# Sliding-attention values stored through SyncE's queue, part of the output stage's inputs loaded earlier, and GpSimd's weight splits put ahead of its gate products

## The chip, the cores and the metric

The kernel runs on one core of one Trainium2 chip. The metric is the time of one execution on the device in microseconds, from the first instruction to the last. TensorE is written PE (its weight loads PEld), VectorE DVE, ScalarE ACT, GpSimd POOL, and SyncE SP; "SPq" in a row is an instruction of SP that starts a DMA.

## The reference

One layer of a hybrid streaming encoder, 4096 tokens, width 1024, all in float32.

```python
proj = x @ w_in[i]
aq, ak, av, ag, bq, bk, bv, bg = jnp.split(proj, split_at, axis=-1)
ya = chunk_relbias_attention(...)          # 8 heads, own chunk of 64 and 8 before it, learned bias
ya = ya * jax.nn.silu(ag)
qb, kbh = partial_rope(bq...), partial_rope(bk...)
yb = sliding_window_sink_gqa(qb, kbh, bv..., sinks[i])   # 8 query heads, 2 key heads, window 128, sinks
yb = yb * jax.nn.silu(bg)
mix = jnp.concatenate([ya, yb], axis=-1) @ w_out[i]
h = DN_ALPHA * x + mix
h = h + jax.nn.sigmoid(h @ w_ple_gate[i]) * (p[i] @ w_ple_proj[i])
x = layer_norm(h, ln_g[i], ln_b[i])
```

## The kernel before

The program has five stages: the input projection, the chunked attention A (8 heads), the sliding attention B, the output projection, and the gate product with the LayerNorm. Every large product takes its float32 operands as two parts, hi and lo (`hi` is the operand rounded to fp32r, `lo` the rest), and adds three products. The two projections and the gate product use a Strassen-like scheme of 7 block products instead of 8. Intermediate results go through DRAM: `ya_d` and `yb_d` (attention values, not yet divided by the softmax sums), `r_d` (the reciprocals of those sums), `g_d` (the gates), `mix_d` (the output projection).

Each engine has its own instruction list, written out by hand in the order in which it runs; the engines meet only through semaphores. The change touches the border between attention B and the output projection.

**Attention B.** A loop `for step in range(B_ALL + B_DRAIN)`, with `B_ALL` = 64 units and 9 steps of drain, stands in the lists of PE, DVE, ACT and SP. A unit is four chunks of one query pair; two units make a double (`d`, 32 of them). At step s, PE scores unit s; DVE takes the maxima and writes the small `b_shift` tile (L1942), ACT takes the exponentials (`prob_b`, L1392) one step later, PE transposes them, ACT and DVE split them (`ptb_hi` L1399, `ptb_lo` L1912), and PE multiplies by the values six steps after the scores. At step 8 + 2d ACT and DVE each copy one half of double d from PSUM to `y_b` (L1406, L1934). `y_b` holds four doubles, so the copy of d waits until the store of d - 4 has landed (`by_stored`). The store to `yb_d` is `store_yb(d)` (L1019), a DMA started by POOL. SP meanwhile loads queries, keys and values of the next of four groups (`GROUP` = 16 steps) with `load_bq`, `load_bk`, `load_bv`, and near the end the first weight blocks.

**Output projection.** Tokens go in 16 pairs (`C_PAIRS`) of 256. For pair p, SP loads `yin` (`load_y`: `ya_d` L853 into rows 0 to 3, `yb_d` L854 into rows 4 to 7), `g_c` (`load_g`, L857) and `r_c` (`load_r`, L862: each row of reciprocals broadcast to 64 partitions, two DMAs). POOL's `y_gate(p)` multiplies: gates by reciprocals (L1089), `yin` by reciprocals (L1093), the upper half by the gates (L1097), six instructions of 128x512 in all. DVE (`token_sum`, `block_lo`) and ACT (`block_hi`) then make the seven token blocks of the pair, and PE runs seven block products. The weights come in seven blocks too: SP loads them (`load_w_block`, L848), and POOL splits blocks 0 and 1 (`w_pool_hi` L1073, `w_pool_lo` L1080, one instruction of 128x2048 each), ACT and DVE the others. DVE's `part_sum` (L2025) adds the parts into `mst`, which has one buffer of two halves; `store_mix` (L867) stores it, and the next pair's first two `part_sum` wait for that (`mix_stored`).

Before the first block product PE also transposes the last sums of attention B (`b_recip_transpose(1, 5)`, L2382), which wait for DVE's `b_recip` (L1899, L1901) in step 70, behind the last copy of `y_b` in DVE's list.

Of the kernel before, what the change touches and what calls it, by code (L numbers as in the profile page):

```python
# [15 lines left out]
P = 128  # L16
# [192 lines left out]
def build(nc, x_blocks, x, pT, pos, w_blocks, w_values, rel_rev, sinks, w_out, w_gate, w_ple, ln_g, ln_b, rope_const, out):  # L209
# [4 lines left out]
    with ctx:  # L214
# [353 lines left out]
        def _(sp):  # L568
# [280 lines left out]

            def load_y(p):  # L850
                cols = slice(p * PT, p * PT + PT)
                done = yin_loaded[p % 3]
                sp.dma_start(yin[p % 3][:, 0:KH, :], ya_d[:, :, :, cols].rearrange("k h d t -> (h d) k t")).then_inc(done, 16)  # L853
                sp.dma_start(yin[p % 3][:, KH:KT, :], yb_d[:, cols].rearrange("(k p) t -> p k t", p=P)).then_inc(done, 16)  # L854
# [5 lines left out]
            def load_r(p):  # L860
                for hd in range(2):
                    sp.dma_start(r_c[p % 2][hd * HEAD:hd * HEAD + HEAD, :, :],  # L862
                                 r_d[:, hd, p * PT:p * PT + PT].unsqueeze(0).to_broadcast([HEAD, KT, PT])
                                 ).then_inc(r_loaded[p % 2], 16)

# [4 lines left out]
            for step in range(B_ALL + B_DRAIN):  # L870
# [13 lines left out]
                if step == 3 * GROUP + 1:  # L884
# [5 lines left out]
                    load_w_block(0, 1)  # L890
                if step == 3 * GROUP + 6:
                    store_recip_b(0)
                if step == 3 * GROUP + 9:
# [41 lines left out]
            for p in range(C_PAIRS):  # L935
# [26 lines left out]
                store_mix(p, 0)  # L962

# [21 lines left out]
        def _(pool):  # L985
# [27 lines left out]

            def store_yb(d):
                pair, s, i = b_unit(2 * d)
                t0 = s * B_HALF + 4 * i * CHUNK
# [1524 lines left out]
```

## Time and profile before

| | us |
|---|---|
| median of three runs | 2508.59 (2503.12 to 2510.26) |
| the profiled execution's own time | 2506.6 |
| its span | 2504.8 |
| attention B to the first output product | about 1558 to 1730 |
| output projection | about 1730 to 2055 |

| engine | busy us | share of the span |
|---|---|---|
| PE | 2385.0 | 95% |
| PEld | 2086.3 | 83% |
| DVE | 1884.9 | 75% |
| ACT | 1332.8 | 53% |
| POOL | 787.0 | 31% |

The busy shares are averages over stages with different limits. In the page's slices of 62.6 us PE is at 0.9 nearly everywhere; the slices from 1628 to 1816 us read 9, 6, 7, and the DMA engines' 8, 8, 8. Of that stretch the rows below tell more.

### The profile page before, as it was taken

How to read it: one execution, taken by the hardware profiler on the slowest of the kernel's cores; microseconds unless marked ns; L12 is line 12 of the kernel's file. 1: busy time of each engine (PE TensorE's matmuls, PEld its weight loads, DVE VectorE, ACT ScalarE, POOL GpSimd, SP SyncE). 2: the span in 40 equal slices, each digit the busy share in tenths (PEclk: the TensorE clock that was granted, in tenths of full speed). 3: DMA queues.
4: the chain of work that ended last, by engine and by line, in shares of the span. 5: the costliest groups of instructions: out<-in, count | busy, mean ns of one | idle time of the engine just before them, and what ended most of it. 6: DMA issues, size and time to landing. Idle time of an engine off the chain costs nothing.

```text
span 2504.8 us, 38217 instructions
## 1 busy us (share of the span) xinstructions
PE 2385.0 (95%) x13236; PEld 2086.3 (83%) x13236; DVE 1884.9 (75%) x3376; ACT 1332.8 (53%) x2704; POOL 787.0 (31%) x781
## 2 busy tenths in 40 slices
PE   6999999999999999989999998996799999999996
PEld 4778987898889788989999998985688788888885
DVE  8888688959885989568888886788567757666664
ACT  4343443434342434358888887995233346656553
POOL 1100000000000000016667654115655415777776
PEclk9999999999999999989999999998899999999998
DMA  3655355444645374587776755888888565454441
GB/s 130 209 157 161 113 192 166 120 183 143 193 127 186 114 210 118 165 279 226 225 225 223 240 166 173 296 274 220 202 201 183 159 226 169 118 142 124 129 128 55
DMA packets 288941, 442.86 MB, mean 177 GB/s; under 512 B 83552, under 2 KB 178928, under 8 KB 281968
## 3 DMA queue, kind: packets, MB, share of 16 engines
q1 hardware_dynamic: 275536, 396.63, 52.1%
q0 software_dynamic: 13216, 43.81, 6.9%
q8 instruction: 107, 1.75, 0.3%
q14 instruction: 82, 0.67, 0.1%
HBM read 288.57 MB, written 152.84 MB: 176 GB/s over the span
## 4 chain that ended last, share of the span: by engine, by line
PE 48%; DVE 23%; issue 15%; DMA 7%; ACT 5%; POOL 1%; SPq 1%; DVEq 0%; POOLq 0%; ACTq 0%
PE psum L2196 38%; PE psum L2199 9%; DVE pt_lo L1873 7%; DVE snap L1649 3%; ACT prob_b L1392 3%; DVE wop_lo L1601 2%; DMA qk_d<-stage_out 1%; DMA r_c<-r_d 1%; DVE stage_out L1666 1%; PE psum L2445 1%; DVE w_raw L1595 1%; DVE xt_lo L1608 1%; DVE small L1857 1%; DVE prob L1857 1%; DVE xs_lo_b L1608 1%
## 5 line engine op out<-in xcount | busy, mean ns | idle before, releaser
L1026 POOL DMA_DIRECT2D wt_in<-in_w_out x16 | 11.4, 717 | 985.2 <-SPq L814 985.2
L2196 PE MATMUL psum<-w_piece,blk_hi 128*128 128x512 f32 x1024 | 317.3, 391 | 1.1 <-DVE blk_lo L2005 1.0
L2199 PE MATMUL psum<-w_piece,blk_hi 128*128 128x512 f32 x768 | 241.0, 395 | 16.9 <-DVE mst L2025 13.7
L1857 DVE CUSTOM_DVE_ANT_0 prob<-psum,bias 128x640 f32<-128x640 f32 (+4 forms) x256 | 199.2, 778 | 74.8 <-issue 74.2
L1211 ACT ACTIVATE wop_hi<-w_raw 128x512 fp32r<-128x512 f32 x272 | 165.3, 622 | 140.5 <-DVE w_raw L1595 106.6
L1340 ACT ACTIVATE prob<-prob,small 128x640 f32<-128x640 f32 (+4 forms) x256 | 203.9, 797 | 61.8 <-DVE small L1857 61.8
L2196 PEld LDWEIGHTS psum<-w_piece,blk_hi 128*128 128x128 f32 x1024 | 193.2, 189 | 42.2 <-DVE blk_lo L2005 1.4
L2196 PE MATMUL psum<-xs_lo_b,wop_hi 128*128 128x512 f32 x528 | 206.8, 392 | 0.0
L1873 DVE TENSOR_TENSOR pt_lo<-psum,pt_hi 128x640 fp32r<-128x640 f32 (+4 forms) x256 | 199.2, 778 | 4.2 <-ACT pt_hi L1349 4.2
L2196 PE MATMUL psum<-w_piece,blk_lo 128*128 128x512 f32 x512 | 200.2, 391 | 0.0
L2196 PE MATMUL psum<-xt_hi,wop_hi 128*128 128x512 f32 x480 | 188.5, 393 | 9.3 <-DVE wop_lo L1601 6.5
L1601 DVE TENSOR_TENSOR wop_lo<-w_raw,wop_hi 128x512 fp32r<-128x512 f32 x272 | 184.5, 685 | 6.9 <-ACT wop_hi L1211 6.8
L2196 PE MATMUL psum<-xt_hi,wop_lo 128*128 128x512 f32 x480 | 187.4, 391 | 0.0
L2196 PE MATMUL psum<-xt_lo,wop_hi 128*128 128x512 f32 x480 | 187.4, 390 | 0.0
L2199 PEld LDWEIGHTS psum<-w_piece,blk_hi 128*128 128x128 f32 x768 | 143.0, 189 | 50.5 <-DVE blk_lo L2005 17.6
L2274 PE MATMUL psum<-ident,prob 128*128 128x128 f32 x1200 | 179.9, 279 | 0.3 <-DVE pt_lo L1873 0.3
L2196 PE MATMUL psum<-pt_hi,av 128*128 128x256 f32 x720 | 170.4, 265 | 0.3 <-DVE pt_lo L1873 0.3
L1349 ACT ACTIVATE pt_hi<-psum 128x640 fp32r<-128x640 f32 (+4 forms) x256 | 168.1, 657 | 3.5 <-PE psum L2274 3.4
L2196 PE MATMUL psum<-pt_lo,av 128*128 128x256 f32 x720 | 168.8, 281 | 0.0
L1649 DVE TENSOR_TENSOR snap<-snap,psum 128x512 f32<-128x512 f32 x240 | 163.2, 681 | 3.2 <-PE psum L2196 1.6
L2196 PE MATMUL psum<-xs_hi_a,wop_hi 128*128 128x512 f32 x352 | 140.9, 400 | 23.5 <-DVE wop_lo L1601 11.2
L2199 PE MATMUL psum<-w_piece,blk_lo 128*128 128x512 f32 x384 | 150.4, 392 | 0.0
(238 smaller groups left out, 6718.1 us busy)
## 6 DMA issues: line engine op xcount, KB each, us to landing
w_raw<-in_w_blocks SPq DMA_DIRECT2D x152, 256.0 KB, 4.3
qk_d<-stage_out SPq DMA_DIRECT2D x72, 512.0 KB, 4.2
v_d<-stage_out SPq DMA_DIRECT2D x64, 320.0 KB, 2.3
bq_d<-stage_out SPq DMA_DIRECT2D x64, 256.0 KB, 4.0
g_d<-stage_out SPq DMA_DIRECT2D x64, 256.0 KB, 2.3
bq<-bq_d SPq DMA_DIRECT2D x32, 512.0 KB, 5.6
r_c<-r_d SPq DMA_DIRECT2D x32, 512.0 KB, 14.9
mix_d<-mst SPq DMA_DIRECT2D x32, 512.0 KB, 3.2
```

The source lines that it names most:

```text
L1211: act.activation(wop_hi[:, n % W_RING, :, :], a22(a) if i == 6 else w_raw[:, i, :, :], ACT.Copy).then_inc(w_hi_done, 1)
L1340: act.activation(prob[:, r, NBW - n * P:NBW], prob[:, r, NBW - n * P:NBW], ACT.Exp, bias=a_low(r), scale=-1.0, accum_out=a_sum[:, s, t:t + ...
L1349: act.activation(pt_hi[:, (t // 2) % PT_SLOTS, e + BAND - n:e + BAND, e * P:e * P + P], src.rearrange("p (j q) -> p j q", q=P), ACT.Copy). ...
L1392: last = act.activation(prob_b[:, q, c, lo:P], psum[:, u % 2, c * P + lo:c * P + P], ACT.Exp, bias=b_shift[:, col + c:col + c + 1], scale= ...
L1601: dve.tensor_tensor(wop_lo[:, n % W_RING, :, :], raw, wop_hi[:, n % W_RING, :, :].bitcast(f32), ALU.subtract).then_inc(w_split, 1)
L1608: dve.tensor_tensor(x_lo[name][:, kh, :], x_raw(g, name)[:, kh, :], x_hi[name][:, kh, :].bitcast(f32), ALU.subtract).then_inc(x_split, 1)
L1649: dve.tensor_tensor(dst, x0, x1, ALU.add).then_inc(sum_done, 1)
L1857: dve.tensor_tensor_reduce(out=prob[:, r, NBW - n * P:NBW].rearrange("p (a b) -> p a b", a=2), in0=psum[:, 0:2, 0:n * P // 2], in1=bias[:, ...
L1873: dve.tensor_tensor(pt_lo[at], src.rearrange("p (j q) -> p j q", q=P), pt_hi[at].bitcast(f32), ALU.subtract).then_inc(probsT_split, 1)
L2196: return pe.matmul(dst, lhs, rhs, start=start, stop=stop)
L2199: return pe.matmul(dst, lhs, rhs, start=False, stop=stop, skip_group_check=True)
L2274: last = pe.transpose(psum[:, b, (j % 4) * P:(j % 4) * P + P], prob[:, t % RING, NBW - (n - j) * P:NBW - (n - j - 1) * P], ident[:, :])
```

## The change

SP's list: `store_yb` moves from POOL to SP. It stands at the end of each odd step from 9 on, so store d comes one step after the copy of d. `load_y` and `load_r` are cut in two, so that the rows of attention A (`ya_d`, reciprocals 0 to 3) can be loaded alone; for pairs 0 and 1 these rows and the gates are loaded at step 16, the rows of attention B at step 57. Behind the attention, pair 2's loads stand before the last reciprocals' store and wait for `y_ready` 1. In the loop over pairs, `load_g` and `load_r` of pair p + 4 move from before the two `store_mix` of pair p to behind them.

POOL's list: the 32 stores leave it, the two weight splits stand first, then the gate products of all pairs. ACT and DVE: the blocks 0 and 1 of pair 0, which stood within steps 69 and 70, stand behind the loop (ACT's block 0 before, block 1 behind its copy of the last reciprocals).

```diff
@@ sync
+            def load_ya(p): ...    # yin rows 0 to KH from ya_d
+            def load_yb(p): ...    # yin rows KH to KT from yb_d
             def load_y(p):
-                cols = slice(p * PT, p * PT + PT)
-                done = yin_loaded[p % 3]
-                sp.dma_start(yin[p % 3][:, 0:KH, :], ya_d[...]).then_inc(done, 16)
-                sp.dma_start(yin[p % 3][:, KH:KT, :], yb_d[...]).then_inc(done, 16)
+                load_ya(p)
+                load_yb(p)
-            def load_r(p):
+            def load_r(p, rows=slice(0, KT)):
                 for hd in range(2):
-                    sp.dma_start(r_c[p % 2][hd * HEAD:hd * HEAD + HEAD, :, :], ...
+                    sp.dma_start(r_c[p % 2][hd * HEAD:hd * HEAD + HEAD, rows, :], ...
+            def store_yb(d):
+                ...
+                sp.wait_ge(by_copied, d + 1)
+                sp.wait_ge(by_half_copied, d + 1)
+                sp.dma_start(yb_d[...], y_b[y_rows(d), d % 2, :, :]).then_inc(by_stored[d % 4], 16)
@@ sync, loop over steps
+                if step == GROUP:
+                    sp.wait_ge(wt_stored, 16 * 16)
+                    sp.wait_ge(recip_stored, 16)
+                    for p in range(2):
+                        load_ya(p)
+                        load_g(p)
+                        load_r(p, slice(0, KH))
                 if step == 3 * GROUP + 9:
                     for stored in by_stored:
                         sp.wait_ge(stored, 16 * (3 * B_UNITS // 4))
-                    sp.wait_ge(recip_stored, 16)
                     sp.wait_ge(brecip_stored, 16 * 4)
-                    load_y(0)
-                    load_g(0)
-                    load_r(0)
-                if step == 3 * GROUP + 10:
-                    load_y(1)
-                    load_g(1)
-                    load_r(1)
+                    for p in range(2):
+                        load_yb(p)
+                        load_r(p, slice(KH, KT))
                 if step == B_ALL:
                     sp.wait_ge(bscores_done, B_ALL)
                     for b in (3, 4, 5):
                         load_w_block(0, b)
+                if step % 2 == 1 and step >= 9:
+                    store_yb((step - 9) // 2)
             sp.wait_ge(bvalues_done, B_DOUBLES)
             load_w_block(0, 6)
+            sp.wait_ge(y_ready, 1)
+            load_g(2)
+            load_r(2)
+            load_y(2)
             store_recip_b(1)
-            load_y(2)
-            for p in range(2, 4):
-                sp.wait_ge(y_ready, p - 1)
-                load_g(p)
-                load_r(p)
+            sp.wait_ge(y_ready, 2)
+            load_g(3)
+            load_r(3)
@@ sync, loop over pairs
                 if p + 3 < C_PAIRS:
                     load_y(p + 3)
-                if p + 4 < C_PAIRS:
-                    sp.wait_ge(y_ready, p + 3)
-                    load_g(p + 4)
-                    load_r(p + 4)
                 ...
                 store_mix(p, 0)
+                if p + 4 < C_PAIRS:
+                    sp.wait_ge(y_ready, p + 3)
+                    load_g(p + 4)
+                    load_r(p + 4)
@@ gpsimd
-                pool.wait_ge(r_loaded[p % 2], 32 * (p // 2 + 1))
+                pool.wait_ge(r_loaded[p % 2], 32 * (p // 2 + 2))
-            for d in range(B_DOUBLES):
-                store_yb(d)
-                if d == B_DOUBLES - 8:
-                    w_pool_hi(0)
-                ...
-            for p in range(2, C_PAIRS):
+            for b in W_BY_POOL[0]:
+                w_pool_hi(b)
+                w_pool_lo(0, b)
+            for p in range(C_PAIRS):
                 y_gate(p)
```

POOL's list at the end of attention B. Before; `yb_d<-y_b` are the stores, `w_piece` the two parts of a weight block, `g_c` and `yin` the six gate products of a pair:

```order
L1019 DMA yb_d<-y_b 64x4x256 [waits by_half_copied,by_copied] x25
L1073 CAST w_piece<-w_in_piece 128x2048 [waits cw_loaded0]
L1019 DMA yb_d<-y_b 64x4x256 [waits by_half_copied,by_copied]
L1080 TENSOR_TENSOR w_piece<-w_in_piece,w_piece 128x2048 [waits cw_pool_hi]
L1019 DMA yb_d<-y_b 64x4x256 [waits by_half_copied,by_copied]
L1089 TENSOR_TENSOR g_c<-g_c,r_c 128x512 [waits r_loaded0,g_loaded0]
L1089 TENSOR_TENSOR g_c<-g_c,r_c 128x512
L1093 TENSOR_TENSOR yin<-yin,r_c 128x512 [waits yin_loaded0]
L1093 TENSOR_TENSOR yin<-yin,r_c 128x512
L1097 TENSOR_TENSOR yin<-yin,g_c 128x512 [waits g_scaled]
L1097 TENSOR_TENSOR yin<-yin,g_c 128x512
L1019 DMA yb_d<-y_b 64x4x256 [waits by_half_copied,by_copied]
```

And now:

```order
L1085 CAST w_piece<-w_in_piece 128x2048 [waits cw_loaded0]
L1092 TENSOR_TENSOR w_piece<-w_in_piece,w_piece 128x2048 [waits cw_pool_hi]
L1085 CAST w_piece<-w_in_piece 128x2048 [waits cw_loaded1]
L1092 TENSOR_TENSOR w_piece<-w_in_piece,w_piece 128x2048 [waits cw_pool_hi]
L1101 TENSOR_TENSOR g_c<-g_c,r_c 128x512 [waits r_loaded0,g_loaded0]
L1101 TENSOR_TENSOR g_c<-g_c,r_c 128x512
L1105 TENSOR_TENSOR yin<-yin,r_c 128x512 [waits yin_loaded0]
```

In between the stores stood every other instruction of POOL; now none does, and both splits wait only for their block.

SP's list, new, around step 16 (`bk`, `bq` keys and queries of the next group):

```order
L739 DMA bq<-bq_d 128x1x1024
L852 DMA yin<-ya_d 128x4x256 [waits recip_stored,wt_stored]
L863 DMA g_c<-g_d 128x4x256
L868 DMA r_c<-r_d 64x4x256 x2
L852 DMA yin<-ya_d 128x4x256
L863 DMA g_c<-g_d 128x4x256
L868 DMA r_c<-r_d 64x4x256 x2
L753 DMA bk_hi<-qk_d 128x1x2048
L877 DMA yb_d<-y_b 64x4x256 [waits by_half_copied,by_copied]
L753 DMA bk_lo<-qk_d 128x1x2048
L739 DMA bq<-bq_d 128x1x1024 [waits bscores_done]
L877 DMA yb_d<-y_b 64x4x256 [waits by_half_copied,by_copied]
```

The eight loads between the first `bq` and `bk_hi` are new there, 3 MB together, and the stores of `y_b` stand behind them in the same list.

SP's list in the loop over pairs, before and then now, for one pair:

```order
L853 DMA yin<-ya_d 128x4x256 [waits blk_split]
L854 DMA yin<-yb_d 128x4x256
L857 DMA g_c<-g_d 128x4x256 [waits y_ready]
L862 DMA r_c<-r_d 64x8x256 x2
L867 DMA mix_d<-mst 128x1024 [waits part_summed] x2
```

```order
L852 DMA yin<-ya_d 128x4x256 [waits blk_split]
L856 DMA yin<-yb_d 128x4x256
L881 DMA mix_d<-mst 128x1024 [waits part_summed] x2
L863 DMA g_c<-g_d 128x4x256 [waits y_ready]
L868 DMA r_c<-r_d 64x8x256 x2
```

The wait for `y_ready` no longer stands ahead of the stores of `mst`.

## Rows read from the trace of the kernel before

**Rows 1.** Attention B by windows: stretch, length, busy PE, PEld, DVE, ACT, POOL, clock, DMA share, GB/s.
```profile
1570.00:1730.00 160.00, 134.06 (x1099) 126.45 (x1098) 128.24 (x224) 137.73 (x586) 43.83 (x44) 0.93 0.86 266
```

**Rows 2.** Waits of PE, 1700 to 2060: total us, times, longest.
```profile
PE psum L2382 <- DVE b_sum L1901: 14.8, 1, 14.8
PE psum L2199 <- DVE mst L2025: 13.7, 7, 11.8
```

**Rows 3.** Chain that ended last, 1690 to 1785: start us, us, what.
```profile
1689.51 17.29 DMA r_c<-r_d
...
1714.38 13.15 DMA yb_d<-y_b
...
1728.34 0.58 DVE b_sum L1899
1728.94 0.96 DVE b_sum L1901
...
1769.29 13.71 DMA mix_d<-mst
```

**Rows 4.** Timeline of PE (first output product) and ACT (sinks): start us, us, instruction.
```profile
1730.17 1.19 PE L2196 MATMUL psum<-w_piece,blk_hi 128*128 128x512 f32 x2
...
1715.75 0.95 ACT L1370 ACTIVATE b_shift<-b_shift,sink_sb 128x32 f32<-128x32 f32 x4
```

**Rows 5.** Timeline of POOL, 1645 to 1715.
```profile
1645.95 0.64 POOL L1019 DMA_DIRECT2D yb_d<-y_b  x1 [4.11 <-ACT y_b L1406]
...
1663.39 0.63 POOL L1019 DMA_DIRECT2D yb_d<-y_b  x1 [4.09 <-ACT y_b L1406]
...
1687.87 1.91 POOL L1073 CAST w_piece<-w_in_piece 128x2048 fp32r<-128x2048 f32 x1
...
1693.49 4.54 POOL L1080 TENSOR_TENSOR w_piece<-w_in_piece,w_piece 128x2048 fp32r<-128x2048 f32 x1
...
1706.94 2.52 POOL L1089 TENSOR_TENSOR g_c<-g_c,r_c 128x512 f32<-128x512 f32 x2 [5.05 <-DMA r_c<-r_d]
```

**Rows 6.** Timeline of DVE, 1685 to 1784.
```profile
1685.76 0.67 DVE L1934 COPY y_b<-psum 64x512 f32<-64x512 f32 x1
...
1687.86 1.96 DVE L1942 TENSOR_SCALAR b_shift<-small,sink_sb 128x4 f32<-128x4 f32 x1
...
1693.28 4.78 DVE L1942 TENSOR_SCALAR b_shift<-small,sink_sb 128x4 f32<-128x4 f32 x1
...
1705.84 0.68 DVE L1934 COPY y_b<-psum 64x512 f32<-64x512 f32 x1
...
1708.00 0.25 DVE L1942 TENSOR_SCALAR b_shift<-small,sink_sb 128x4 f32<-128x4 f32 x1
...
1727.62 0.68 DVE L1934 COPY y_b<-psum 64x512 f32<-64x512 f32 x1 [5.23 <-DMA yb_d<-y_b]
...
1738.90 0.68 DVE L2005 TENSOR_TENSOR blk_lo<-yin,blk_hi 128x512 fp32r<-128x512 f32 x1
...
1761.31 0.68 DVE L2025 TENSOR_TENSOR mst<-u,psum 128x512 f32<-128x512 f32 x1
...
1783.02 0.69 DVE L2025 TENSOR_TENSOR mst<-s,psum 128x512 f32<-128x512 f32 x1 [11.95 <-DMA mix_d<-mst]
```

**Rows 7.** Windows of the first pairs, columns as in Rows 1.
```profile
1785.05:1790.32 5.27, 5.27 (x13) 4.16 (x14) 2.35 (x4) 1.15 (x2) 1.68 (x2) 0.53 0.95 147
1795.79:1798.50 2.71, 2.71 (x14) 2.24 (x13) 0.69 (x1) 0.63 (x1) 0.00 (x0) 1.00 0.98 328
```

**Rows 8.** DMA issues of 1686.7 to 1688.3 (SP) and 1597.8 to 1599 (POOL): KB, us to landing.
```profile
g_c<-g_d SPq DMA_DIRECT2D x1, 512.0 KB, 8.4
...
yb_d<-y_b POOLq DMA_DIRECT2D x1, 256.0 KB, 7.1
```

**Rows 9.** Timeline of SP.
```profile
1687.88 0.51 SPq L857 DMA_DIRECT2D g_c<-g_d  x1
...
1767.51 4.07 SPq L867 DMA_DIRECT2D mix_d<-mst  x2
```

More of the change, by code:

```diff
@@ L848, in load_w_block, with load_ya, load_yb @@
                 sp.dma_start(w_in_block(b), src).then_inc(cw_loaded[b], 16)
+            def load_ya(p):
+                cols = slice(p * PT, p * PT + PT)
+                sp.dma_start(yin[p % 3][:, 0:KH, :], ya_d[:, :, :, cols].rearrange("k h d t -> (h d) k t")).then_inc(yin_loaded[p % 3], 16)
+            def load_yb(p):
+                cols = slice(p * PT, p * PT + PT)
+                sp.dma_start(yin[p % 3][:, KH:KT, :], yb_d[:, cols].rearrange("(k p) t -> p k t", p=P)).then_inc(yin_loaded[p % 3], 16)
             def load_y(p):
-                cols = slice(p * PT, p * PT + PT)
-                done = yin_loaded[p % 3]
-                sp.dma_start(yin[p % 3][:, 0:KH, :], ya_d[:, :, :, cols].rearrange("k h d t -> (h d) k t")).then_inc(done, 16)
-                sp.dma_start(yin[p % 3][:, KH:KT, :], yb_d[:, cols].rearrange("(k p) t -> p k t", p=P)).then_inc(done, 16)
+                load_ya(p)
+                load_yb(p)
             def load_g(p):
@@ L858, in load_g @@
                              ).then_inc(g_loaded[p % 2], 16)
-            def load_r(p):
+            def load_r(p, rows=slice(0, KT)):
                 for hd in range(2):
-                    sp.dma_start(r_c[p % 2][hd * HEAD:hd * HEAD + HEAD, :, :],
-                                 r_d[:, hd, p * PT:p * PT + PT].unsqueeze(0).to_broadcast([HEAD, KT, PT])
+                    sp.dma_start(r_c[p % 2][hd * HEAD:hd * HEAD + HEAD, rows, :],
+                                 r_d[rows, hd, p * PT:p * PT + PT].unsqueeze(0).to_broadcast([HEAD, rows.stop - rows.start, PT])
                                  ).then_inc(r_loaded[p % 2], 16)
+            def store_yb(d):
+                pair, s, i = b_unit(2 * d)
+                t0 = s * B_HALF + 4 * i * CHUNK
+                sp.wait_ge(by_copied, d + 1)
+                sp.wait_ge(by_half_copied, d + 1)
+                sp.dma_start(yb_d[pair * P:pair * P + 4 * HEAD, t0:t0 + 4 * CHUNK].rearrange("(h d) t -> d h t", d=HEAD),
+                             y_b[y_rows(d), d % 2, :, :]).then_inc(by_stored[d % 4], 16)
             def store_mix(p, r):
@@ L1012, in _ @@
                                ).then_inc(bias_stored, 16)
-            def store_yb(d):
-                pair, s, i = b_unit(2 * d)
-                t0 = s * B_HALF + 4 * i * CHUNK
-                pool.wait_ge(by_copied, d + 1)
-                pool.wait_ge(by_half_copied, d + 1)
-                pool.dma_start(yb_d[pair * P:pair * P + 4 * HEAD, t0:t0 + 4 * CHUNK].rearrange("(h d) t -> d h t", d=HEAD),
-                             y_b[y_rows(d), d % 2, :, :]).then_inc(by_stored[d % 4], 16)
             def load_weights(m, k, c):
@@ L1476, in _ @@
                     w_block_hi(0, 2)
-                if step == B_ALL + 5:
-                    block_hi(0, 0)
-                if step == B_ALL + 6:
-                    block_hi(0, 1)
+            block_hi(0, 0)
             b_recip_copy(1)
+            block_hi(0, 1)
             block_hi(0, 2)
@@ L2081, in _ @@
                 b_step(step)
-                if step == B_ALL + 5:
-                    token_sum(0, 0)
-                    block_lo(0, 0)
-                if step == B_ALL + 6:
-                    token_sum(0, 1)
-                    block_lo(0, 1)
+            token_sum(0, 0)
+            block_lo(0, 0)
+            token_sum(0, 1)
+            block_lo(0, 1)
             token_sum(0, 3)
```

9 lines of the change are left out of this document (removed).

## The prediction

> **What bounds the kernel now.** I read the page first. PE is busy for 95% of the span, so only stretches in which it stands still can give time back; the slices show two, between 1690 and 1800 us, where the DMA share is high too. Then PE's waits of that stretch: two long ones, 14.8 us for the transpose of the last sums and 11.8 us for `mst` [rows 2]. Then the chain, to see what stood behind each.
>
> The first gap ends at the first output product, 1730.17 [rows 4]: the transpose ahead of it followed the reciprocals, done at 1728.94 + 0.96 = 1729.9 [rows 3], so 14.8 us of waiting began near 1715.1, when the last value product was done. DVE stood still until 1727.62 in its last copy of `y_b`, which waited for a store [rows 6]; that store was started by POOL only at 1714.38 and took 13.15 us [rows 3], because POOL had first done the gate products of pair 0, which themselves waited for `r_c` [rows 5].
>
> The second gap: DVE was ready at 1783.02 - 11.95 = 1771.1 to write `mst`, and waited until 1783.0 for the store of pair 0's [rows 6]. SP started that store at 1767.51 [rows 9], for in its list a wait for the gate product of pair 2 stood ahead; it landed at 1783.0 [rows 3].
>
> The attention itself: over 160 us ACT is busy 137.7, DVE 128.2, the DMA engines 0.86 [rows 1]. The store rows give its pace: 1645.95 to 1663.39, 17.44 us for four doubles, 4.36 each [rows 5].
>
> **The change part by part.** Six terms; minus is a gain.
>
> *a. The last copy of `y_b`.* With the stores on SP, double 27's store no longer stands behind POOL's gate products. The copy can follow the last values at 1715.1, and be done before the sinks. ACT's sink terms end at 1715.75 + 0.95 = 1716.7 [rows 4]; DVE's `b_recip` takes 0.58 + 0.96 [rows 3], to 1718.2; `token_sum` and `block_lo` of block 0, now behind it, take 0.68 each [rows 6], to 1719.6. PE starts at about 1719.8, not 1730.2: **-10.4 us**, if the attention ends when it did.
>
> *b. The splits of weight blocks 0 and 1.* Beside POOL's CAST of 1.91 us and subtraction of 4.54 us [rows 5], DVE's `b_shift`, at best 0.25 us, took 1.96 and 4.78 us [rows 6], and ACT cannot start its exponentials before it. The price: from the copy of `y_b` at 1685.76 to the third after it, at 1705.84 [rows 6], are 20.1 us, and three doubles take 13.1 at 4.36: 7.0 us. Before, only block 0 paid it; block 1's split lay in the first gap and cost nothing. That cover is gone: both now lie in the attention. They are no longer started right after a store, that is right after a copy, which put each of the four instructions just ahead of a `b_shift`, so a split may cost less; I take 5 each: 10 - 7 = **+3 us**, between -7 (both hidden) and +7 (7 each).
>
> *c. The gate products of pairs 0 and 1.* Their inputs land earlier (below), so up to twelve instructions of 2.52 / 2 = 1.26 us [rows 5] fall into the last 8 steps. The one `b_shift` beside such a product took 0.25 us, no longer [rows 6]; the two beside the splits were held to the end of POOL's instruction. Seven steps, about half a product each if they hit: 7 x 0.63 = 4.4, less some slack of DVE: **+3 us**, between 0 and 7 x 1.26 = 9.
>
> The Trainium skill ("SBUF — State Buffer", section "SBUF: two separate sides") says that GpSimd and VectorE share a port pair as an exclusive lock held for a whole instruction. The splits' rows agree. By that rule the gate products too would hold `b_shift`, and term c would be near its upper half.
>
> *d. 3 MB of loads at step 16 (about 1594 us), and stores behind them.* Price of an `r_c` load: `g_c` landed at 1687.88 + 8.4 = 1696.3 [rows 8, 9], `r_c` at 1689.51 + 17.29 = 1706.8 [rows 3], so its 1 MB took 10.5 us. The halves for two pairs are again 1 MB. `ya_d` and `g_d`, 2 MB, take 6 to 7 us at the rate of the stage's better stretches, some 300 GB/s (266 is its mean [rows 1]). Together 17 us of transfers, put into a stage whose DMA engines have 14% free. `store_yb(4)` stands behind them and 1 MB of keys: at about 1594 + 2 + 17 + 4 + 1 it lands at 1618 to 1619, where it took 7.1 us before [rows 8]. Copy 8 needs it four doubles, 17.4 us, after copy 4, near 1615. So it waits 3 to 4 us, copy 9 perhaps one more; later stores find the backlog worn off. SP's own issue time costs nothing: the keys are needed 14 steps (30 us) later. **+5 us**, between 0 and 17 (nothing absorbed).
> The second burst (`yb_d`, upper `r_c`, 2 MB at step 57) lies where 5 MB lay before. Store 24 behind it lands about 17 us later, just when copy 28 needs it: nothing, with up to 8 in the rival below.
>
> *e. The wait for `mst`.* `store_mix` of pair 0 is now issued as soon as its last sum exists, at 1761.31 + 0.68 = 1762.0 [rows 6], 32 us after the first product, and not 37 [rows 9]. Ahead of it are pair 3's `r_c` and `yin`, loaded earlier than before by the 17 us of term d. I let it land within 5 us, at 37; DVE wants it at 1771.1 - 1730.2 = 41. PE's wait of 11.8 us goes: **-11.8**, between -11.8 and 0. What is late next is nothing near: pair 4's `g_c` and `r_c`, issued one store later than before, have over 10 us to spare.
>
> *f. The clock.* After that gap PE ran 13 products in 5.27 us at a granted 0.53, later 14 in 2.71 at 1.00 [rows 7], so 1.2 instead of 2.4 GHz after it had stood still. Without the gap: **-2.6**. After the first gap PE starts slow either way (it still waits some 4.6 us), so nothing there.
>
> The moves within ACT's and DVE's lists cost nothing more than term a holds; pairs 2 to 15 run as before.
>
> Sum: -10.4 + 3 + 3 + 5 - 11.8 - 2.6 = **-13.8 us**. The profiled execution took 2506.6 us, which gives 2492.8; the median shown is 2508.6, 2.0 above it, which gives 2494.8. I state 2495. With b, c and d all at their lower or all at their upper ends it would be 2477 or 2517.
>
> **The rivals.**
>
> *R1, the attention absorbs all* (b, c, d near zero). For it: the DMA engines have gaps, and `b_shift` was quick beside a gate product. Against: ACT has little slack, the splits did hold `b_shift`. -10.4 - 14.4 = -24.8: 2484 us.
>
> *R2, the second gap stays.* The mix store still comes late, now behind the broadcast `r_c` of pair 3 in the same queue, or pair 2's gates become late. For it: `r_c` took 17.29 us to land in a full queue. Against: w blocks 3 to 5 are loaded before instead of behind. Then e and f are zero and -10.4 + 11 = +0.6: 2509 us, no change.
>
> *R3, slower: the stores of `y_b` starve in SP's queue.* One mechanism: what SP issues is served in order, so each store stands behind loads that POOL's own queue let it pass (7.1 us beside 2 MB of keys). It decides from the point at which a store lands more than 17.4 us after its copy, and stays so: 17 us at the first burst (nothing absorbed), 8 at the second, half of e and f lost through the same backlog. -10.4 + 3 + 3 + 17 + 8 - 7.2 = +13.4: 2522 us. Against: the DMA share is under 1, and a standing attention asks for no loads, so the backlog shrinks.
> The Trainium skill ("DMA: Bandwidth & Descriptors", section "Queues, rings and completion order") says that each DMA engine serves the queue rows in turn, packet by packet. By that rule a store in POOL's row has a share at once, and in SP's row none until what is ahead is done; no row here shows a store in SP's row in this stage.
>
> *R4, the change doesn't do what it says:* POOL runs the splits first but `y_ready` still comes last, since `r_c` lands late. The gap would end with the gates of pair 0; at 1706.8 + 7.5 they were ready before 1715 even before, so I give it no chance of its own.
>
> **How the numbers follow.** The forecast has 0.50, R1 0.18, R2 0.20, R3 0.12. The forecast's own range is 2488 to 2502. To hold 8 in 10 the range goes from a little below R1 to a little above R2: 2481 to 2513. A difference under 0.3%, 7.5 us, can't be told from none. Faster: 0.44 of the forecast, 0.18, 0.02 of R2: 0.64. Same: 0.06 + 0.15 + 0.03 of R3 = 0.24. Slower: 0.03 + 0.09 = 0.12.
>
> **What the profile after would show.** a: the last `y_b` copy waits for no DMA, and PE's wait at the transpose is 3 to 5 us. b: two pairs of long `b_shift` near 1675 and 1690. c: `b_shift` of 0.5 to 1.5 us during gate products. d: DVE or ACT waits for `yb_d<-y_b` at copies 8 and 9, 3 to 5 us in all; none there is R1, over 10 is R3. e: no wait of PE for `mst` over 3 us, the mix store landing under 10 us. f: a granted clock of 1.00 from the fortieth us of the projection on. The prediction is wrong if the attention grows by over 20 us, or if PE stands still for another 10 us before pair 3.

## The result, and the profile after

| | before | after |
|---|---|---|
| median of 5 runs | 2508.59 us (2503.12 to 2511.89) | 2492.70 us (2492.22 to 2493.89) |
| span of the profiled execution | 2504.8 | 2491.4 |
| ratio after to before | | 0.9943, 95% interval 0.993 to 0.9956 |

The change makes the kernel 15.9 us faster by the medians; by the ratio's interval it is 11 to 18 us. The forecast was 2495.

PE's waits, 1540 to 2060 us, that is from the end of attention A to the end of the output projection; us in total, times, longest:

```profile
PE psum L2356 <- DVE ptb_lo L1912: 11.7, 6, 5.2
...
PE psum L2197 <- DVE blk_lo L2005: 4.5, 1, 4.5
PE psum L2380 <- DVE b_sum L1901: 3.0, 1, 3.0
PE psum L2197 <- DVE mst L2025: 2.3, 3, 1.2
```

The transpose now waits 3.0 us instead of 14.8, and `mst` costs 2.3 instead of 13.7 [rows 2]. Two waits are new: 5.2 us within the attention, and 4.5 us for `blk_lo`.

DVE around its copies of `y_b`: first near the loads of step 16, then at the end of the attention; start, length, and in brackets the idle time ahead:

```profile
1608.25 0.68 DVE L1934 COPY y_b<-psum 64x512 f32<-64x512 f32 x1
1618.45 0.68 DVE L1934 COPY y_b<-psum 64x512 f32<-64x512 f32 x1 [5.63 <-DMA yb_d<-y_b]
...
1683.86 0.69 DVE L1934 COPY y_b<-psum 64x512 f32<-64x512 f32 x1
1684.57 2.79 DVE L1942 TENSOR_SCALAR b_shift<-small,sink_sb 128x4 f32<-128x4 f32 x1
...
1692.41 1.75 DVE L1942 TENSOR_SCALAR b_shift<-small,sink_sb 128x4 f32<-128x4 f32 x1
...
1695.43 3.37 DVE L1942 TENSOR_SCALAR b_shift<-small,sink_sb 128x4 f32<-128x4 f32 x1
...
1705.59 0.67 DVE L1934 COPY y_b<-psum 64x512 f32<-64x512 f32 x1
...
1712.52 1.25 DVE L1942 TENSOR_SCALAR b_shift<-small,sink_sb 128x4 f32<-128x4 f32 x1
...
1725.31 0.68 DVE L1934 COPY y_b<-psum 64x512 f32<-64x512 f32 x1 [0.93 <-PE psum L2194]
1726.82 0.29 DVE L1899 TENSOR_TENSOR b_sum<-b_sum,b_shift 128x128 f32<-128x128 f32 x1 [0.82 <-ACT b_shift L1372]
```

The last copy waits for no store any more, where it stood for 5.23 us behind one [rows 6]. But copy 8, at 1618.45, now waits 5.63 us for a store, and the three long `b_shift` of 1684 to 1699 lie beside POOL's two splits, each ending with the POOL instruction beside it (1684.57 + 2.79 = 1687.36, and 1682.79 + 4.55 = 1687.34). POOL:

```profile
1682.79 4.55 POOL L1092 TENSOR_TENSOR w_piece<-w_in_piece,w_piece 128x2048 fp32r<-128x2048 f32 x1
1692.24 1.89 POOL L1085 CAST w_piece<-w_in_piece 128x2048 fp32r<-128x2048 f32 x1 [4.90 <-DMA w_in_piece<-wt_d]
1694.21 4.56 POOL L1092 TENSOR_TENSOR w_piece<-w_in_piece,w_piece 128x2048 fp32r<-128x2048 f32 x1
...
1705.02 2.53 POOL L1101 TENSOR_TENSOR g_c<-g_c,r_c 128x512 f32<-128x512 f32 x2 [6.25 <-DMA r_c<-r_d]
1707.52 2.52 POOL L1105 TENSOR_TENSOR yin<-yin,r_c 128x512 f32<-128x512 f32 x2
...
1717.44 2.50 POOL L1109 TENSOR_TENSOR yin<-yin,g_c 128x512 f32<-128x512 f32 x2
```

The last three rows are gate products of pairs 0 and 1, which ran from 1705 to 1720, all within the attention; a single one takes 1.25 us, and `b_shift` at 1712.52 was held for just that. Before, the second pair's ran at 1725 us and later.

PE at the first output product and at the new wait, then windows of the first new wait (PE standing, then back at the lower clock), of the second, and of the whole projection (columns as in [rows 1]):

```profile
1728.24 0.30 PE L2380 MATMUL psum<-ident,b_sum 128*128 128x128 f32 x1 [2.97 <-DVE b_sum L1901]
1729.29 1.22 PE L2194 MATMUL psum<-w_piece,blk_hi 128*128 128x512 f32 x2 [0.75 <-DVE blk_lo L2005]
...
1753.17 1.22 PE L2197 MATMUL psum<-w_piece,blk_hi 128*128 128x512 f32 x2 [4.51 <-DVE blk_lo L2005]
```

```profile
1615.00:1620.00 5.00, 0.00 (x0) 0.03 (x1) 1.55 (x4) 1.29 (x5) 0.00 (x0) 0.64 1.02 415
1620.00:1625.00 5.00, 5.00 (x24) 4.83 (x25) 3.39 (x7) 4.30 (x21) 0.00 (x0) 0.50 1.04 404
...
1750.00:1760.00 10.00, 6.83 (x24) 5.50 (x25) 7.45 (x8) 1.79 (x3) 7.14 (x5) 0.83 0.90 132
...
1729.20:2034.30 305.10, 296.73 (x1284) 242.31 (x1285) 198.18 (x240) 105.98 (x164) 125.45 (x87) 0.99 0.82 193
```

The first product starts at 1729.29, against 1730.17 [rows 4]. So nearly all of the gain lies behind it: the same products, from the first one of pair 0 to the first transpose of `h`, took 305.1 us. The same window before:

```profile
1730.10:2047.70 317.60, 299.78 (x1285) 243.42 (x1286) 213.75 (x239) 105.97 (x164) 137.40 (x92) 0.97 0.75 187
```

PE's idle time fell from 17.8 to 8.4 us, its busy time by 3.0 us for the same products (the mean granted clock rose from 0.97 to 0.99). What follows took 457.1 us in both. SP's list shows both causes, of the late store 4 and of the earlier store of `mst`:

```profile
1600.17 4.91 SPq L868 DMA_DIRECT2D r_c<-r_d  x2
1605.12 0.76 SPq L753 DMA_DIRECT2D bk_hi<-qk_d  x1
1605.98 0.59 SPq L877 DMA_DIRECT2D yb_d<-y_b  x1
...
1733.20 3.00 SPq L856 DMA_DIRECT2D yin<-yb_d  x1
1736.25 9.10 SPq L838 DMA_DIRECT2D r_d<-recipb_t  x4
...
1761.82 2.33 SPq L881 DMA_DIRECT2D mix_d<-mst  x2
1764.19 0.50 SPq L863 DMA_DIRECT2D g_c<-g_d  x1
```

Store 4 is issued at 1605.98, 12 us after the first of the eight new loads, since SP itself stood while issuing them (4.91 us for two), and it took 12.4 us more to land, against 7.1 [rows 8]. The store of pair 0's sums goes out at 1761.82, 0.03 us after its last sum (1761.11 + 0.68), and ahead of pair 4's loads. It landed 8.7 us later, 41.2 us after the first product, where the forecast had 37; DVE's first `mst` of the next pair came only at 1772.84, as PE had meanwhile stood 4.5 us for `blk_lo`. Before, the store went out at 1767.51 and took 14 [rows 3, 9].

### The profile page after: what moved, and what is told of

Its sections match the earlier page's. It is cut to its first block, busy times and chain, and to the rows that moved or that the text cites. A ratio compares the mean times of both kernels' runs of the same rounds, so it can differ in the third digit from the quotient of the medians.

```text
span 2491.4 us, 38221 instructions
## 1 busy us (share of the span) xinstructions
PE 2385.2 (96%) x13236; PEld 2086.3 (84%) x13236; DVE 1866.3 (75%) x3376; ACT 1333.3 (54%) x2704; POOL 758.8 (30%) x749
## 3 DMA queue, kind: packets, MB, share of 16 engines
q8 instruction: 107, 1.75, 0.3%
## 4 chain that ended last, share of the span: by engine, by line
PE 48%; DVE 24%; issue 15%; DMA 5%; ACT 4%; SPq 2%; POOL 0%; DVEq 0%; POOLq 0%; ACTq 0%
PE psum L2194 37%; PE psum L2197 10%; DVE pt_lo L1873 7%; DVE snap L1649 3%; DVE wop_lo L1601 3%; ACT prob_b L1394 2%; DMA qk_d<-stage_out 2%; DVE stage_out L1666 1%; DVE w_raw L1595 1%; PE psum L2443 1%; DVE xt_lo L1608 1%; DMA w_raw<-in_w_blocks 1%; DVE small L1857 1%; DVE prob L1857 1%; DVE swap L1657 1%
## 5 line engine op out<-in xcount | busy, mean ns | idle before, releaser
L2194 PE MATMUL psum<-xt_hi,wop_hi 128*128 128x512 f32 x480 | 188.0, 392 | 10.9 <-DVE wop_lo L1601 7.2
## 6 DMA issues: line engine op xcount, KB each, us to landing
mix_d<-mst SPq DMA_DIRECT2D x32, 512.0 KB, 12.1
```

Source lines behind the costliest of these rows:

```text
L2194: return pe.matmul(dst, lhs, rhs, start=start, stop=stop)
```

## The experiments

All ratios are to runs of the kernel before on the same chip; the chip isn't the same for all experiments, so between experiments the ratios compare better than the medians. "The changed kernel" is the one after, ratio 0.9943. Rows are of one execution each, and two things differ between executions without a cause in the edits. The first copy of `y_b` came between 1575.7 and 1579.1 us in the twelve profiles. And from the first copy to the last, four kernels with the same attention (the changed one, and three below: reciprocals first, distinct rows, order undone) took 147.5, 144.9, 144.8 and 145.5 us. So a difference of 2 to 3 us in the length of the attention, between two profiles, can have no cause in the edits.

### Which part brings the gain

**The mix stores' order alone**, in the kernel before:

```diff
-                if p + 4 < C_PAIRS:
-                    sp.wait_ge(y_ready, p + 3)
-                    load_g(p + 4)
-                    load_r(p + 4)
                 ...
                 store_mix(p, 0)
+                if p + 4 < C_PAIRS:
+                    sp.wait_ge(y_ready, p + 3)
+                    load_g(p + 4)
+                    load_r(p + 4)
```

> The kernel before, with only the loads of g_c and r_c of pair p + 4 moved behind the two stores of mst. Theory (terms e and f stand on their own: the mst wait of 11.8 us came from SP's wait for y_ready ahead of the store): 10 to 14 us less than before, about 2495 us, the first gap of 14.8 us unchanged. Rival (the store is late because the queue is full of r_c, which comes through the rest of the change only): under 4 us less, 2505 us or more, the wait for mst still over 8 us.

Measured: 2492.78 us, ratio 0.9955 (0.9941 to 0.997), not to be told from the changed kernel. PE's waits there:

```profile
PE psum L2382 <- DVE b_sum L1901: 12.3, 1, 12.3
PE psum L2199 <- DVE mst L2025: 3.4, 2, 3.0
```

The first gap stays and the second shrinks from 11.8 to 3.0 us. As far as the runs can tell, that is the whole gain of the change: this one move of three calls brings it alone.

**The same order undone in the changed kernel**:

```diff
+                if p + 4 < C_PAIRS:       # back ahead of store_mix
+                    sp.wait_ge(y_ready, p + 3)
+                    load_g(p + 4)
+                    load_r(p + 4)
                 ...
-                if p + 4 < C_PAIRS: ...   # behind store_mix
```

> The changed kernel with one part undone: g and r of pair p + 4 stand ahead of the stores of mst again. Theory A, that order alone makes the second gap: SyncE waits for the gates of pair 3 (done near 1757), issues 1.5 MB and only then the first store, near 1763, which lands behind the broadcast r_c, near 1777; VectorE needs it at 1771. PE waits 6 us for mst and runs a few us at half clock: 6 to 9 us slower than the changed kernel, 2499 to 2502, ratio 0.9965 to 0.9975. Rival, since the gates of pairs 0 and 1 are now done within the attention, the wait for y_ready no longer holds the store, and the time is the changed kernel's, 0.9943. Second rival, the full old gap of 11.8 + 2.6: a ratio of 1.000.

Measured: 2502.14 us, ratio 0.999 (0.998 to 0.9999), so by the ratios 12 us slower than the changed kernel, by the medians 9. SP, then PE's waits:

```profile
1755.41 1.70 SPq L863 DMA_DIRECT2D g_c<-g_d  x1
1757.15 6.35 SPq L868 DMA_DIRECT2D r_c<-r_d  x2
1763.54 2.86 SPq L881 DMA_DIRECT2D mix_d<-mst  x2
```

```profile
PE psum L2197 <- DVE mst L2025: 10.6, 8, 7.5
PE psum L2197 <- DVE blk_lo L2005: 5.1, 1, 5.1
```

SP spends 8 us on issuing pair 4's loads, and the store goes 3.2 us after its sum (ready at 1760.37), 36.3 us after the first product (1727.22) where the changed kernel has it at 32.5. Then it lands behind 1.5 MB, in 14.0 us. The gap is 7.5 us, near the 6 expected, but the ratio, 0.999, lies nearer to the second rival (1.000) than to the 0.9965 to 0.9975 expected. Seven short waits for `mst` follow in later pairs, 3.1 us in all, and PE's busy time, which the expectation had only as "a few us" of half clock, is 301.4 us for 296.8: from the first product to the first transpose of `h` it is 318.4 us, for 305.0 in the changed kernel and 317.6 in the one before. So undoing the order alone gives back all that the change won in the projection. All other parts of the change together, without this order, are worth 0.1% (0 to 0.2%).

### The burst of loads at step 16

**No early loads** (the changed kernel; all inputs of pairs 0 and 1 at step 57):

```diff
                 if step == GROUP:
                     sp.wait_ge(wt_stored, 16 * 16)
                     sp.wait_ge(recip_stored, 16)
-                    for p in range(2): load_ya(p); load_g(p); load_r(p, slice(0, KH))
                 if step == 3 * GROUP + 9:
-                    for p in range(2): load_yb(p); load_r(p, slice(KH, KT))
+                    for p in range(2): load_y(p); load_g(p); load_r(p)
```

> The changed kernel with nothing loaded at step 16: all of pairs 0 and 1 is loaded at step 57, as before the change. Theory (early loads cost 8.1 us in the attention, but 5 MB at step 57 hold store 24 by about 30 us against 17.4 that copy 28 can wait, and pair 1's gates come late): the copies 8 to 10 are on time, copy 28 waits over 10 us, and the whole is 3 to 10 us more than the changed kernel, about 2498 us. Rival (the burst at step 57 is off the path as it was when POOL stored): 8 us less than the changed kernel, 2485 us.

Measured: 2494.57 us, 0.9958 (0.9943 to 0.9972), no difference from the changed kernel. The wait moved from copy 8 to copy 28:

```profile
1722.41 0.68 DVE L1931 COPY y_b<-psum 64x512 f32<-64x512 f32 x1 [12.56 <-DMA yb_d<-y_b]
```

No copy from 8 to 27 waited for a store. So behind 5 MB in one place of SP's list a copy waited 12.6 us, behind 3 and 2 MB in two places 5.6 and not at all: the wait goes with the length of the burst ahead of the store. The time follows less. From the first copy to the last it took 151.2 us, nearly 4 more than in the changed kernel and not 7, as the waits differ, because the wait of 5.6 us had 2.5 us of slow doubles behind it.

**The last reciprocals' store ahead of pair 2's loads** (the changed kernel, for the new `blk_lo` wait):

```diff
+            store_recip_b(1)
             sp.wait_ge(y_ready, 1)
             load_g(2)
             load_r(2)
             load_y(2)
-            store_recip_b(1)
```

> The changed kernel with one move in SP's list: the last reciprocals' store (store_recip_b(1)) stands ahead of pair 2's loads instead of behind them. In the changed kernel DVE waited 4.1 us for that store ahead of block 6 of pair 0, PE 4.5 us, and PE came back at 1.2 GHz. Theory (the store was queued behind 2.5 MB of loads of which r_c alone takes 10 us): PE's wait of 4.5 us and the slow stretch after it go, 5 to 7 us less than the changed kernel, about 2487 us. Rival (block 6 is late for another reason, its weights or its sum): no difference, 2493 us. Rival 2 (pair 2's loads start later now, behind PE's transpose, and its gates become the wait): 2 to 5 us back, 2488 to 2491.

Measured: 2490.42 us, 0.9945 (0.993 to 0.996). The `blk_lo` wait is gone (0.4 us), but the time isn't: a wait of 5.6 us for `mst` stands in its place. The two mix stores were issued as soon as their sums were ready (1753.75 and 1757.12, the first 28.6 us after the first product), but took 14.3 and 12.0 us, and PE, not held up before, came to pair 1's sums earlier. The theory's 5 to 7 us didn't come, and neither rival named this wait.

```profile
PE psum L2197 <- DVE mst L2025: 6.1, 2, 5.6
```

**The early loads spread**, on top of this:

```diff
-                    for p in range(2): load_ya(p); load_g(p); load_r(p, slice(0, KH))
+                if step in (GROUP + 5, 2 * GROUP + 5):
+                    load_r(step // GROUP - 1, slice(0, KH))
+                if step in (GROUP + 12, 2 * GROUP + 12):
+                    load_ya(step // GROUP - 1)
+                if step in (GROUP + 14, 2 * GROUP + 14):
+                    load_g(step // GROUP - 1)
```

> x1 with the 3 MB of early loads not all at step 16 but one at a time at steps 21, 28, 30, 37, 44 and 46, where the DMA engines had gaps before. Theory (the attention's copies 8 to 10 were late by 8.1 us only because the burst held up the stores of y_b in one queue): the DVE wait of 5.6 us for a store goes, 6 to 9 us less than x1, about 2480 us. Rival (the stage has no DMA time to give, so the 17 us of transfers cost the same wherever they stand): no difference to x1.

Measured: 2483.14 us, 0.9917 (0.9899 to 0.9934): 7.3 us under the kernel just above on the same chip, the slowest of its four runs (2486.1) below the fastest of that one's five (2489.2), and near the 8.1 that the two profiles give for term d. No copy waited for a store. The burst's price is real, and it comes from the place, not from the bytes.

**Other source rows for `r_c`** (the changed kernel). `r_c` reads each row of 64 reciprocals 64 times; here it reads as many distinct rows of the gates, so that it multiplies by other values:

```diff
-  r_d[rows, hd, p * PT:p * PT + PT].unsqueeze(0).to_broadcast([HEAD, rows.stop - rows.start, PT])
+  g_d[rows.start * HEAD:rows.stop * HEAD, p * PT:p * PT + PT].rearrange("(k p) t -> p k t", p=HEAD)
```

> The changed kernel with r_c filled from rows of g_d, a different one for each partition, instead of one row of reciprocals sent to 64 partitions; same bytes and the same 1 KB pieces, so the gate products multiply by other values and only the time counts. Theory (r_c is slow, 10 us per MB, because 64 reads go to one address): r_c lands in under 7 us in the projection instead of 14, copy 8 waits under 2 us for its store instead of 5.6, 5 to 8 us less than the changed kernel. Rival (its 1 KB pieces or its 64 partitions make it slow): the landing times and the whole as in the changed kernel.

Measured: 2489.63 us, 0.9926 (0.9904 to 0.9948), not to be told from the changed kernel. DMA issues of 1728 to 1800, in the changed kernel and here, KB and us to landing:

```profile
r_c<-r_d SPq DMA_DIRECT2D x8, 512.0 KB, 16.0
```

```profile
r_c<-g_d SPq DMA_DIRECT2D x7, 512.0 KB, 9.1
```

The shared source makes the load slow, but copy 8 still waited 4.7 us, where the theory wanted under 2. So the burst's cost is mostly its volume in front of the store, and the shared rows explain about 1 us of it.

### GpSimd's instructions beside the attention

**Splits in four pieces**, on top of the spread loads (the same for `pool.tensor_tensor`):

```diff
-                pool.tensor_copy(w_hi_block(b), w_in_block(b)).then_inc(cw_pool_hi, 1)
+                for k in range(KH):
+                    last = pool.tensor_copy(w_hi_block(b)[:, k, :], w_in_block(b)[:, k, :])
+                last.then_inc(cw_pool_hi, 1)
```

> x3 with each of GpSimd's four split instructions of 128x2048 cut into four of 128x512. Theory (DVE's b_shift is held to the end of the one GpSimd instruction that runs, so the length of that instruction is the price): the long b_shift of 2 to 4 us become at most 1.3 us, the attention is 3 to 6 us shorter, about 2478 us against x3's 2483. Rival (the two engines hinder each other by the bytes that they move, whatever the instruction): b_shift stalls the same in sum, no difference to x3.

Measured: **2475.55 us, 0.9878 (0.9858 to 0.9898)**, the best version: 31 us under the kernel before, and by the ratios 0.4% under the spread loads alone (intervals that just fail to meet; 7.6 us by the medians, on two chips). DVE and POOL in it:

```profile
1677.82 5.01 POOL L1097 TENSOR_TENSOR w_piece<-w_in_piece,w_piece 128x512 fp32r<-128x512 f32 x4
...
1680.35 1.25 DVE L1948 TENSOR_SCALAR b_shift<-small,sink_sb 128x4 f32<-128x4 f32 x1
```

No `b_shift` took over 1.26 us, while POOL's two instructions of a block became longer (2.29 + 5.01 for 1.89 + 4.55 us). ACT's waits for `b_shift` from 1570 to 1740 fell to 2.8 us, from 8.3 with the spread loads alone. From the first copy of `y_b` to the last it took 131.8 us, for 135.7: 3.9 less, within the 3 to 6 expected. So the rows of these two profiles explain about 4 us of the 8 to 10 by which the runs differ.

**Splits behind the gate products of pairs 0 and 1**, with the spread loads:

```diff
-            for b in W_BY_POOL[0]: w_pool_hi(b); w_pool_lo(0, b)
-            for p in range(C_PAIRS): y_gate(p)
+            for p in range(2): y_gate(p)
+            for b in W_BY_POOL[0]: w_pool_hi(b); w_pool_lo(0, b)
+            for p in range(2, C_PAIRS): y_gate(p)
```

> x3 with GpSimd's two weight splits behind the gate products of pairs 0 and 1 instead of ahead of them. Theory (the splits cost 8.7 us in the attention, wherever in it they stand; behind it they stand in the first product's way): the attention is 7 to 9 us shorter, the gap before the first two products longer by as much or more, 0 to 6 us more than x3. Rival (the order of splits before gates is what costs; last is best): 4 us or more less than x3.

Measured: 2488.79 us, 0.9922 (0.9902 to 0.9943). With the splits first it was 2483.14 and 0.9917 on another chip: 5.7 us less by the medians, 1.2 by the ratios, which doesn't settle a difference. The profile, of the slowest of its four runs, does show the exchange:

```profile
PE psum L2198 <- POOL w_piece L1094: 9.4, 2, 7.0
```

From the first copy of `y_b` to the last it took 130.6 us, 5.1 less than with the splits first, but PE then waited 9.4 us for the splits. They cost at least as much behind the attention as in it.

**Stores still on GpSimd, but pair 0's gates behind store 27, not 26** (with the mix order):

```diff
                 if d == B_DOUBLES - 6:
-                    y_gate(0)
-                if d == B_DOUBLES - 5:
                     w_pool_hi(1)
                     w_pool_lo(0, 1)
+                if d == B_DOUBLES - 5:
+                    y_gate(0)
```

> x2 (the kernel before with the loads behind the stores of mst) with GpSimd's gate product of pair 0 behind store 27 instead of 26, and the second weight split one store earlier; the stores of y_b stay on GpSimd, nothing is loaded early. Theory (term a is only a matter of one store standing behind one gate product): the last copy of y_b waits for no DMA, the splits cost their 2 to 3 us more within the attention, the first product comes 4 to 8 us earlier, 3 to 7 us less than x2's 2493. Rival (the queue of DMAs is so full that store 27 lands late anyway, 13 us after its start): no difference to x2.

Measured: 2497.97 us, 0.9968 (0.9954 to 0.9981), where the mix order alone had 0.9955: not the 3 to 7 us less of the theory. Its twelve runs lie between 2493.0 and 2506.5, and the profile is of the slowest, so the rows below can show more than the median has. In it the first gap did shrink (4.9 us at the transpose), but two other delays came:

```profile
PE psum L2196 <- DVE blk_lo L2005: 13.3, 1, 13.3
```

```profile
1707.46 2.51 POOL L1089 TENSOR_TENSOR g_c<-g_c,r_c 128x512 f32<-128x512 f32 x2
1708.13 6.74 DVE L1942 TENSOR_SCALAR b_shift<-small,sink_sb 128x4 f32<-128x4 f32 x1
```

DVE's first `mst` waited 11.6 us for the stores of `yb_d`, because stores 29 to 31 stood behind pair 1's gate products, and one `b_shift` was held over all six products of pair 0 (they ended at 1714.8, `b_shift` at 1714.9). In this order, too, stores and gate products get in each other's way on GpSimd.

**The pieces without the moved stores** (the kernel before, the mix order, the four pieces):

```diff
+                if p + 4 < C_PAIRS: ...   # behind store_mix, no longer ahead
-                pool.tensor_tensor(w_lo_block(b), ..., ALU.subtract).then_inc(cw_pool_split, 1)
+                for k in range(KH):
+                    last = pool.tensor_tensor(w_lo_block(b)[:, k, :], ..., ALU.subtract)
+                last.then_inc(cw_pool_split, 1)
```

> The kernel before, with two edits only: g and r of pair p + 4 behind the stores of mst, and each of the four split instructions cut into four of 128x512. The stores of y_b stay with GpSimd, nothing is loaded early. Theory A, the splits cost by the length of one instruction: b_shift waits at most 1.3 us, 3 to 5 us less in the attention than with the mix move alone (ratio 0.9955), so 2488 to 2490 and a ratio of 0.9935 to 0.9945; the first gap of 12 us stays, since POOL still does pair 0's gates before the last stores. Then SyncE's stores and the spread loads are worth the other 12 to 15 us of the best version (0.9878). Rival, the pieces are all that counts: about 2478, a ratio near 0.988, and moving the stores is worth nothing.

Measured: 2494.13 us, 0.9957 (0.9943 to 0.997): neither. It is the time of the mix order alone (0.9955), and the 3 to 5 us expected of the pieces didn't come. The rows show two reasons. POOL and DVE:

```profile
1692.07 5.15 DVE L1946 TENSOR_SCALAR b_shift<-small,sink_sb 128x4 f32<-128x4 f32 x1
1692.24 4.95 POOL L1083 TENSOR_TENSOR w_piece<-w_in_piece,w_piece 128x512 fp32r<-128x512 f32 x4
...
1707.11 2.51 POOL L1093 TENSOR_TENSOR g_c<-g_c,r_c 128x512 f32<-128x512 f32 x2 [6.07 <-DMA r_c<-r_d]
...
1714.53 0.65 POOL L1019 DMA_DIRECT2D yb_d<-y_b  x1
```

The `b_shift` that began just before the four pieces was held over all four. And whatever the attention gains, store 27 goes at 1714.53, when `r_c` has landed and the gates are done, and PE waits for it (14.8 us at the transpose). In the kernel before the same store went 135.5 us after the first copy of `y_b`, here 135.4. So as long as this store stands behind the gate products in POOL's list, a shorter attention doesn't count.

## Why the prediction was right, and where its terms were off

The two profiles, step by step; attention B already began 1.1 us earlier after, from stages that weren't changed. Between medians the gain was 15.9 us, between these two profiles 13.4.

| term | predicted us | measured us | from |
|---|---|---|---|
| a, last copy of `y_b` | -10.4 | -10.9 | PE's wait 14.84 to 2.97, and 0.9 more up to the first product |
| b, splits | +3 | +1.6 | three doubles took 21.7 (1683.86 to 1705.59), 8.6 over 13.1; before 7.0 |
| c, gate products | +3 | +1.4 | the rest of the attention's 11.1 |
| d, burst at step 16 | +5 | +8.1 | copies 10 to 22 all 8.1 later |
| e, `mst` and new waits | -11.8 | -9.5 | PE's idle time 17.82 to 8.37 |
| f, clock | -2.6 | -3.0 | PE's busy time 299.8 to 296.7 |
| sum | -13.8 | -12.3 | with the 1.1: -13.4, 2504.8 to 2491.4 |

*a* was right. It is worth nothing by itself: a returned 10.9 us, and b, c and d together took 11.1. The forecast had it so (-10.4 and +11); the mix order alone, which has none of them, gives the same time. That the sum came out so close is in part luck: b and c were 3.0 us too large together, d 3.1 too small, and the two cancel.

*b and c* were too large by 3.0 us together, and by more in the three other profiles of the same attention: 1.6 us instead of 3.0 with reciprocals first, 1.3 with distinct rows, 1.2 with the order undone. The four split instructions held a `b_shift` three times, for 2.79, 1.75 and 3.37 us, and the first CAST met none. The Trainium skill ("SBUF — State Buffer", section "SBUF: two separate sides") speaks of an exclusive lock for a whole instruction, and would put c near its upper half. On the mechanism it was right and my reading of the one quick `b_shift` [rows 6] was not: beside gate products five of six took 0.54 to 1.26 us. On the price it was too high: these five were held for 3.4 us in sum, and the attention grew by 1.4; that DVE's slack took up the rest is a reading, not tried. The pieces show the mechanism by trial: a quarter of the length, at most 1.26 us held, and 3.9 us less of attention. It isn't the whole mechanism, as the 5.15 us over four pieces show, in the kernel with the stores on POOL.

*d* was too small. I took the copy's wait, 3 to 4 us, and it was 5.6; store 4 landed at 1618.4, within the 1618 to 1619 of the forecast, but the copy would have come at 1612.8 (1618.45 - 5.63), not 1615. And I left out what came behind it: PE stood still for 5.2 us and came back at the lower of its two clock levels (0.50, that is 1.2 GHz, from 1620 to 1625, with PE busy all the time), so the next two doubles took 5.0 and 5.9 us instead of 4.2 and 4.3. I had priced the clock for the second gap and not for this one. "SP's own issue time costs nothing" was wrong too: store 4 was itself issued late, as SP stood 4.9 us over the last two loads. The same happened later: SP stood 11.0 us in the issue of store 8, from 1620.10, and store 9 went out 8.4 us after its copy; it landed 5 us before copy 13 needed it, so this cost nothing. The Trainium skill ("DMA: Bandwidth & Descriptors", section "Queues, rings and completion order") has the queue rows served in turn; the trace agrees so far that a store in SP's row took 12.4 us behind the burst, where one in POOL's had taken 7.1, but the median over all 32 is 6.5 for 5.6. R3's mechanism is real, and its place is right; its size at the first burst was half of what R3 took, and at the second nothing.

*e* was right on why the store was late: with SP's wait for `y_ready` out of the way, it was issued 32.5 us after the first product, where the forecast had 32, and the wait of 11.8 us went. It was wrong on what followed. I let the store land within 5 us, at 37; it took 8.7 and landed at 41.2, when by the forecast DVE wanted it at 41. Pair 3's `r_c`, ahead of it, was issued at 1745.96, later than before (1739.20) and not earlier. That nobody waited for the store was luck, owed to another delay. A wait that I didn't name came: `store_recip_b(1)`, moved behind pair 2's loads, was issued over 9.1 us and landed late, and DVE's `blk_lo` for pair 0's block 6, which has a wait for just that store in its code (L2004), stood 4.08 us. PE's part of it was 4.5 us. The forecast wrote "What is late next is nothing near". The move is in the diff; of every moved DMA it should be asked who waits for its semaphore. Taking that wait away gave nothing measurable, though: `mst` took its place with 5.6 us. The order alone, in the kernel before, left 3.0 us. So the second gap is not gone but close behind, and its length is set by when the first mix store lands.

*f* was right. R1 fell, as the burst was not absorbed; R2's gap stayed only in another form, 4.5 us of its 11.8, with another store behind it.

## What to carry to other kernels

Order within one DMA queue is a schedule: ahead of a store that someone waits for, put nothing that can come later (the move of three calls gave, as far as the runs can tell, all of this change's 0.6%), and ask of every DMA that is moved who waits for its semaphore. A burst of loads costs by where it stands: 3 MB in a row before a store cost 7 to 8 us, part of it through the clock afterwards, and the same bytes spread over two groups made no copy wait. Cut an engine's long instructions short where they hold up another engine on the path, but expect a gain only once the next bound is gone: the pieces shortened the attention by 4 us with the stores moved, and gave nothing without. And when terms cancel in a sum, look at each by itself: a change that is right in total can hold parts that gain nothing.

## What the runs showed of the hardware

- A `b_shift` of 0.25 us was held for one GpSimd instruction in most cases, but in two for a whole run of them back to back: 6.74 us over six gate products, 5.15 over four pieces. Both were in kernels with stores started by POOL right ahead of the run. Whether that is the reason was not tried, and the same kernel with pieces had one `b_shift` beside its first CAST, also right behind a store, held for only 0.67. In the changed kernel and the seven others with the stores on SP none was held for longer than one instruction.
- `b_shift` is not the only VectorE operation that takes longer beside GpSimd's products. In the changed kernel's projection a `blk_lo` of 128x512 at 1753.03 and a `blk_sum` at 1754.71, which read SBUF alone, took 1.76 us each, and 0.68 while POOL was idle (1758 to 1765); one `blk_lo` beside a product, at 1752.42, took 0.69. `ptb_lo` and `mst`, which have an operand in PSUM, took 0.7 beside the products too.
- A load whose 64 partitions read the same DRAM row took 16.0 us to land, one of the same size from distinct rows 9.1. The median of the mix stores behind them fell from 12.1 to 2.9 us, and yet the kernel's time hardly moved: DVE had waited six times for them, 12.5 us in all, but PE only 2.3 us for `mst`. In the kernel before, with the shared row but another order of the list, that median is 3.2, so the order counts too.
- SP can stand in the issue itself: the four small stores of `r_d` took it 9.1 us behind pair 2's loads, and 1.7 us in the kernel before, where they stood ahead of them; two loads of the burst took 4.9 us, one store of `y_b` 11.0, where most take 0.6. That a full queue is the reason was not tried. An instruction that starts a DMA is not free for what is behind it.
